# A scan's products placed in four bursts per step, with a second PSUM bank taken from the attention scores

## What was changed

`z2`, `z3` and `z4` no longer stand alone: all products of the scan follow a burst. b1 is followed by `z5` and `z3` of chunk s - 2, b2 by `z4` and `kk`, b3 by `z1`, b4 by `z2`. Bank 3, one of the four for scores, becomes the second bank of the recurrence (`ZB`: `kk` and `z3`); the scores use banks 0 to 2. The count of bursts goes from 4 x 64 + 7 to 4 x 64 + 8. The offset at which ScalarE runs its part of the scan (`due[hh - 4]`) stays.

```diff
-UNITS = ("b1", "z4", "b2", "b3", "z2", "b4", "z3")
-WITHIN = {"z4": 0.3, "z2": 0.6, "z3": 0.6}
+UNITS = ("b1", "b2", "b3", "b4")
...
-    n = 4 * NCH + 7
+    n = 4 * NCH + 8
...
-        Z = v4(ps[:, 7, :])
-        ZQ = ps[:, 7, :].rearrange("p (h k i) -> p h k i", h=4, k=2)
+        ZA, ZB = v4(ps[:, 7, :]), v4(ps[:, 3, :])
+        ZQ = ps[:, 3, :].rearrange("p (h k i) -> p h k i", h=4, k=2)
...
-            for s in range(-1, NCH + 1):
-                scan, carried = s >= 1, 0 <= s - 1 < NCH - 1
-                if s >= 0:
+            for s in range(-1, NCH + 2):
+                if 0 <= s <= NCH:
                     burst1(s)
+                if 0 <= s - 2 < NCH:
+                    z5(s - 2)
+                if 0 <= s - 2 < NCH - 1:
+                    z3(s - 2)
                 yield
+                if 0 <= s <= NCH:
+                    burst2(s)
                 if 0 <= s - 2 < NCH - 1:
                     z4(s - 2)
-                yield
-                if s >= 0:
-                    burst2(s)
                 if s + 1 < NCH:
                     kk(s + 1)
                 yield
                 if 0 <= s < NCH:
                     burst3(s)
-                if scan:
+                if 0 <= s - 1 < NCH:
                     z1(s - 1)
-                yield
-                if scan:
-                    z2(s - 1)
                 yield
                 if s < NCH:
                     burst4(s)
-                if scan:
-                    z5(s - 1)
-                yield
-                if carried:
-                    z3(s - 1)
+                if 0 <= s - 1 < NCH:
+                    z2(s - 1)
                 yield
...
-                    if u == "b2" and s - 2 >= H:
+                    if u == "b4" and s - 2 >= H:
                         norm_rs(s - 2)
...
-                pe.matmul(ps[:, hh % 4, 0:w * 128], kT[g][:, n * 128:(n + 1) * 128], qt[b % 2][:, 0:w * 128],
+                pe.matmul(ps[:, hh % 3, 0:w * 128], kT[g][:, n * 128:(n + 1) * 128], qt[b % 2][:, 0:w * 128],
                           start=True, stop=True).then_inc(a_s, 1)
...
-            for hh in range(4):
+            for hh in range(3):
                 scores(hh)
...
-                if hh + 4 < NH:
-                    scores(hh + 4)
+                if hh + 3 < NH:
+                    scores(hh + 3)
...
-                act.activation(out=pT[hh % NP][:, 0:w], in_=ps[:, hh % 4, 0:w], func=AF.Exp, scale=SCALE).then_inc(a_p, 1)
+                act.activation(out=pT[hh % NP][:, 0:w], in_=ps[:, hh % 3, 0:w], func=AF.Exp, scale=SCALE).then_inc(a_p, 1)
```

More of the change, by code:

```diff
@@ L971, in half_step_of_units @@
         burst += [b * HB + (i + 1) * HB // k - 1 for i in range(k)]
-    units, q = [], 0
-    for s in range(-1, NCH + 1):
[L974 to L983, removed]
+    return [burst[0]] + burst + [burst[-1]] * 3
 def stage_main(c):
@@ L1058, in stage_main @@
         due = collections.Counter(order)
-        start_of = [order[7 * (s + 1)] for s in range(NCH + 1)] + [NH - 1, NH - 1]
+        start_of = [order[4 * (s + 1)] for s in range(NCH + 1)] + [NH - 1, NH - 1]
         due_sp = collections.Counter(start_of[s] + k * (start_of[s + 1] - start_of[s]) // 9 for s in range(NCH + 1) for k in range(9))
@@ L1115, in delta_sp @@
                     load(cc, p)
-            for s in range(NCH + 2):
+            for s in range(NCH + 3):
                 for load, ahead in ((load_eg, 1), (load_bq, 2), (load_gr, 3), (load_kv, 2)):
@@ L1122, in delta_sp @@
                 yield
-                if s - 2 >= H:
-                    store_y(s - 2)
+                if s - 3 >= H:
+                    store_y(s - 3)
             for j in range(2):
@@ L1164, in burst2 @@
                 i.then_inc(p_b2, 1)
[L1166 to L1177, removed]
             def burst3(s):
+                pe.wait_ge(v_l[2], 2 * (s + 1))
                 if s >= 1:
                     pe.wait_ge(v_f, 2 * s)
-                pe.wait_ge(v_l[2], 2 * (s + 1))
                 level(2).then_inc(p_b3, 1)
[L1185 to L1202, removed]
             def burst4(s):
@@ L1213, in burst4, with kk, z1, z2 @@
                 i.then_inc(p_b4, 1)
+            def kk(cc):
+                pe.wait_ge(d_bq[cc % 3], 32 * (cc // 3 + 1))
+                if cc >= 3:
+                    pe.wait_ge(v_sb, 2 * (cc - 3) + 1)
+                    pe.wait_ge(v_st, 2 * (cc - 3) + 1)
+                elif cc >= 1:
+                    pe.wait_ge(v_a0, 2 * cc)
+                    pe.wait_ge(v_in, cc)
+                for h in range(4):
+                    for p in range(2):
+                        i = pe.matmul(ZQ[half(p), h], BQ[cc % 3][:, p, 4 + h, :], BQ[cc % 3][:, p, h:h + 5:4, :], start=True, stop=True)
+                i.then_inc(p_kk, 1)
+            def z1(cc):
+                pe.wait_ge(g_kq, 2 * cc + 1)
+                pe.wait_ge(v_sb, 2 * cc)
+                pe.wait_ge(v_st, 2 * cc)
+                for h in range(4):
+                    for p in range(2):
+                        i = pe.matmul(ZA[half(p), h], kg[cc % 2][:, h, half(p)], Sb[cc % 2][:, way(cc, p), h], start=True, stop=True)
+                i.then_inc(p_z1, 1)
+            def z2(cc):
+                pe.wait_ge(v_z, cc + 1)
+                pe.wait_ge(v_f, 2 * (cc + 1))
+                for h in range(4):
+                    i = pe.matmul(ZA[:, h], Fbd[:, h], zt[:, h], start=True, stop=True)
+                i.then_inc(p_z2, 1)
             def z5(cc):
@@ L1219, in z5 @@
                     for p in range(2):
-                        pe.matmul(Z[half(p), h], IN[cc % 3][half(p), h], vn[half(p), h], start=(h == 0), stop=False)
+                        pe.matmul(ZA[half(p), h], IN[cc % 3][half(p), h], vn[half(p), h], start=(h == 0), stop=False)
                 for h in range(4):
                     for p in range(2):
-                        i = pe.matmul(Z[half(p), h], qg[cc % 2][:, h, half(p)], Sb[cc % 2][:, way(cc, p), h], start=False, stop=(h == 3))
+                        i = pe.matmul(ZA[half(p), h], qg[cc % 2][:, h, half(p)], Sb[cc % 2][:, way(cc, p), h], start=False, stop=(h == 3))
                 i.then_inc(p_z5, 1)
             def z3(cc):
-                pe.wait_ge(v_o, cc + 1)
+                pe.wait_ge(v_a0, 2 * min(cc + 3, NCH))
+                pe.wait_ge(v_in, min(cc + 3, NCH))
                 pe.wait_ge(g_ktl, 2 * (cc + 1))
                 for h in range(4):
-                    i = pe.matmul(Z[:, h], ktl[cc % 2][:, 0, h], vn[:, h], start=True, stop=True)
+                    i = pe.matmul(ZB[:, h], ktl[cc % 2][:, 0, h], vn[:, h], start=True, stop=True)
                 i.then_inc(p_z3, 1)
             def z4(cc):
-                pe.wait_ge(v_sb, 2 * cc + 1)
-                pe.wait_ge(v_st, 2 * cc + 1)
+                pe.wait_ge(v_o, cc + 1)
                 for h in range(4):
-                    i = pe.matmul(Z[:, h], ktl[cc % 2][:, 1, h], vn[:, h], start=True, stop=True)
+                    i = pe.matmul(ZA[:, h], ktl[cc % 2][:, 1, h], vn[:, h], start=True, stop=True)
                 i.then_inc(p_z4, 1)
             pe.wait_ge(a_one, 4)
-            for s in range(-1, NCH + 1):
-                scan, carried = s >= 1, 0 <= s - 1 < NCH - 1
-                if s >= 0:
+            for s in range(-1, NCH + 2):
+                if 0 <= s <= NCH:
                     burst1(s)
+                if 0 <= s - 2 < NCH:
+                    z5(s - 2)
+                if 0 <= s - 2 < NCH - 1:
+                    z3(s - 2)
                 yield
+                if 0 <= s <= NCH:
+                    burst2(s)
                 if 0 <= s - 2 < NCH - 1:
                     z4(s - 2)
-                yield
-                if s >= 0:
-                    burst2(s)
                 if s + 1 < NCH:
@@ L1291, in burst2, with inverse @@
                     level(2)
-                if s >= 1:
-                    for p in range(2):
-                        dve.tensor_copy(Fbd[half(p), :, half(p)], XY[half(p), :, 3]).then_inc(v_f, 1)
+            def inverse(s):
+                for p in range(2):
+                    dve.tensor_copy(Fbd[half(p), :, half(p)], XY[half(p), :, 3]).then_inc(v_f, 1)
             def kk(cc):
@@ L1324, in z1 @@
                 dve.wait_ge(d_kv[cc % 3], 32 * (cc // 3 + 1))
-                dve.tensor_tensor(zt[:], KV[cc % 3][:, 4:8], Z, ALU.subtract).then_inc(v_z, 1)
+                dve.tensor_tensor(zt[:], KV[cc % 3][:, 4:8], ZA, ALU.subtract).then_inc(v_z, 1)
             def z2(cc):
                 dve.wait_ge(p_z2, cc + 1)
-                dve.tensor_tensor(vn[:], Z, col(c.BETA, cc, 128), ALU.mult).then_inc(v_vn, 1)
+                dve.tensor_tensor(vn[:], ZA, col(c.BETA, cc, 128), ALU.mult).then_inc(v_vn, 1)
             def state(cc, p):
@@ L1338, in state @@
                 d = way(cc, p)
-                dve.tensor_tensor(Sb[(cc + 1) % 2][:, d], Sp[:, d], Z, ALU.add).then_inc(v_sb, 1)
```

(23 more changed lines are left out.)

## The computation

```python
def block(qblk):                                   # A: softmax attention, 8 heads, 2 key/value heads
    sc = jnp.einsum('bkgqd,bksd->bkgqs', qblk, kt)
    p = jax.nn.softmax(sc, axis=-1)
    return jnp.einsum('bkgqs,bksd->bkgqd', p, vt)

def step(state, inp):                              # B: gated DeltaNet, per chunk of 64 positions,
    qc, kc, uc, wc, ac, dc = inp                   # both directions, 4 heads
    v_new = uc - jnp.einsum('...cd,...de->...ce', wc, state)
    o = jnp.einsum('...cd,...de->...ce', qc, state) + jnp.einsum('...ij,...je->...ie', ac, v_new)
    state = state * dc[..., None, None] + jnp.einsum('...cd,...ce->...de', kc, v_new)
    return state, o
```

## Where the time went without the edit

| quantity | value |
| --- | --- |
| time, median of 3 runs | 2556.51 us (2551.15 to 2560.06) |
| the profiled execution: time, span of its slowest core | 2552.67 us, 2551.1 us (core 7) |
| spans of the eight cores | 2526.1 to 2551.1 us |
| busy, whole span | TensorE 95%, ScalarE 67%, VectorE 62%, GpSimd 43% |
| 1800 to 1900 us (the stage of the change) | TensorE 100.00 us, ScalarE 86.98, VectorE 66.37, GpSimd 54.37; granted clock 1.00 |

### Its profile

The page is one execution under the profiler, slowest core; times in us unless marked ns, Lnnn a source line. Parts: engine busy times, 40 slices in busy tenths (PEclk is TensorE's granted clock), DMA queues, the critical chain, the costliest instruction groups (busy, mean ns, idle before and its releaser), DMA issues. The chain is left out here.

```text
span 2551.1 us, 87787 instructions; the slowest of 8 cores (2526.1 to 2551.1 us)
## 1 busy us (share of the span) xinstructions
PE 2421.5 (95%) x31134; PEld 1629.8 (64%) x31134; DVE 1581.4 (62%) x2579; ACT 1719.3 (67%) x4086; POOL 1107.1 (43%) x1110
## 2 busy tenths in 40 slices
PE   4899799999999979999999999999999999989998
PEld 2455344565444447788888888788888888864444
DVE  4688577623777725566666666666666666644444
ACT  4687598733444357888888888888888888861222
POOL 5788645405110024555555555555555555410000
PEclk9899899999999989999999999999999999989999
DMA  7754424426111534333332323233333333329873
GB/s 215 198 159 115 117 44 104 103 59 195 64 63 66 135 75 80 73 83 74 85 83 73 85 75 87 66 75 74 74 73 75 72 74 75 96 78 291 281 269 122
DMA packets 319363, 274.81 MB, mean 108 GB/s; under 512 B 163008, under 2 KB 282832, under 8 KB 318688
## 3 DMA queue, kind: packets, MB, share of 16 engines
q1 hardware_dynamic: 304752, 216.12, 33.7%
q0 software_dynamic: 14192, 53.07, 6.6%
HBM read 189.02 MB, written 80.08 MB: 105 GB/s over the span
## 5 line engine op out<-in xcount | busy, mean ns | idle before, releaser
L1606 ACT ACTIVATE sb_pT<-ps 128x384 bf16<-128x384 f32 (+1 forms) x2752 | 1085.3, 522 | 215.3 <-PE ps L1576 210.9
L1576 PE MATMUL ps<-sb_qt,sb_arena 128*128 128x384 bf16 (+1 forms) x2752 | 897.5, 327 | 19.1 <-DMA sb_qt<-qT_s 9.3
L1593 PE MATMUL ps<-sb_arena,sb_pT 128*128 128x129 bf16 x8192 | 912.6, 220 | 1.1 <-DVE sb_yq L1632 0.7
L1593 PEld LDWEIGHTS ps<-sb_arena,sb_pT 128*128 128x128 bf16 x8192 | 692.1, 98 | 179.6 <-issue 6.9
L1576 PEld LDWEIGHTS ps<-sb_qt,sb_arena 128*128 128x128 bf16 x2752 | 269.0, 98 | 43.5 <-issue 18.8
L1277 DVE COPY sb_W<-ps 128x512 f32<-128x512 f32 x192 | 132.8, 692 | 234.1 <-PE ps L1136 233.4
L784 PE MATMUL ps<-sb_hT,sb_wbf 128*128 128x512 bf16 x1024 | 237.3, 379 | 1.1 <-DVE sb_fst L941 1.1
L1136 PE MATMUL ps<-sb_W 64*64 64x128 f32 (+1 forms) x8192 | 215.0, 242 | 1.2 <-issue 1.2
L716 PE MATMUL ps<-sb_hT,sb_wbf 128*128 128x512 bf16 x768 | 185.8, 386 | 16.4 <-PEq L104 11.6
L1136 PEld LDWEIGHTS ps<-sb_W 64*64 64x64 f32 x8192 | 185.9, 133 | 22.3 <-issue 1.9
L871 ACT ACTIVATE sb_sl<-ps 128x512 f32<-128x512 f32 x128 | 76.4, 597 | 156.4 <-PE ps L784 155.8
(11 more groups left out here) (222 smaller groups left out, 4066.0 us busy)
## 6 DMA issues: line engine op xcount, KB each, us to landing
sb_xt<-x SPq DMA_DIRECT2D x64, 512.0 KB, 5.5
sb_arena<-w_in POOLq DMA_DIRECT2D x10, 2048.0 KB, 12.4
szT_s<-sb_fst SPq DMA_DIRECT2D x128, 128.0 KB, 1.8
sb_BQ<-qk_s SPq DMA_DIRECT2D x128, 128.0 KB, 2.2
sb_GR<-gr_s SPq DMA_DIRECT2D x128, 128.0 KB, 3.7
sb_KV<-kv_s SPq DMA_DIRECT2D x128, 128.0 KB, 3.1
sb_EG<-eg_s SPq DMA_DIRECT2D x128, 128.0 KB, 3.4
sb_sz<-szT_s SPq DMA_DIRECT2D x32, 512.0 KB, 8.7
```

The lines of the kernel that those rows point to most:

```text
L1576: pe.matmul(ps[:, hh % 4, 0:w * 128], kT[g][:, n * 128:(n + 1) * 128], qt[b % 2][:, 0:w * 128], start=True, stop=True).then_inc(a_s, 1)
L1593: i = pe.matmul(acc(a), pT[hh % NP][:, hs(a)], vp[g][:, kt, 0:129], start=(kt == 0 and a == 0), stop=(kt == NT - 1 and a == w - 1))
L1606: act.activation(out=pT[hh % NP][:, 0:w], in_=ps[:, hh % 4, 0:w], func=AF.Exp, scale=SCALE).then_inc(a_p, 1)
```

## Timing with the edit

The edit cost 5.9% of the run time.

| quantity | before | after |
| --- | --- | --- |
| ratio to before, 95% interval | 1 | 1.0586 (1.0526 to 1.0647) |
| the same in us, from 2556.5 | 2556.5 | about 2706 |
| the profiled execution: time, span of its slowest core | 2552.67, 2551.1 (core 7) | 2703.4, 2701.8 (core 2) |

The change makes the kernel 5.9% slower.

What follows compares the result with a forecast made beforehand. The prediction took TensorE to bound the stage, with ScalarE's exponentials moving onto the path; 80 + 38 + 15 - 5 = 128 us slower gave 2685 us, 8 times in 10 within 2625 to 2735 us.

Steps and rivals of the forecast that it cites:

- TensorE bounds the stage, its work stays as it is, and about 5 us of waits go: In the stage of the change: TensorE bounds the time with unchanged work; at most about 5 us of waits at lone products vanish.
- With three in flight the half steps of a gap fall to ScalarE's pace, for 80 us: Between two bursts: TensorE waits for ScalarE's exponentials, losing 0.3 us in each gap, 80 us over 264 bursts.
- the m-th new exponential: In a gap between bursts: ScalarE finishes its m-th exponential about 1.0 + 0.38 (m - 1) us after TensorE resumes.
- The decay and the norm, pushed behind the burst, cost 38 + 15 us: ScalarE's scan activations, now after the burst, delay TensorE: decay 0.6 us x 62 = 38 us, norm in 32 chunks some 15.
- The strongest way to the other side: Longer bursts give ScalarE time to catch up, so only lone waits vanish: 2550 us; faster by over 0.3% had chance 0.04.
- The sum: Whole kernel: 80 + 38 + 15 - 5 = 128 us slower, giving 2685 us.
- the other two terms: In the stage: ScalarE's decay and norm behind the burst, 38 + 15 us, and the vanished lone-product waits, minus 5 us.

## Looking back

### Why the prediction was nearly right, and which term was too small

The main cause is the number of scores in flight. With the products in the four bursts and everything else the same, three in flight instead of four cost 129 us (ratios 1.0615 and 1.0109 to the kernel before). In the kernel before, that edit alone cost 123 of the change's 150 us. Two things make up this cost. TensorE falls to ScalarE's pace within each gap between bursts (77 us with the products in the bursts, 69 us with them alone), and ScalarE's part of the scan, at an offset of 4, falls behind the burst (45 and 54 us). The rest of the loss comes from the products' new place.

The table shows where the time lies by trace, in us against the kernel before, one execution of each. A half step holds one score product of TensorE. Of the time from the start of one such product to the start of the next, 0.333 us counts as the half step's own; the rest goes into a column by what stood between the two.

| kernel | nothing between | a burst | a lone product | pauses over 1 us | whole stage |
| --- | --- | --- | --- | --- | --- |
| the change | +156 | +43 | -50 | +5 | +153 |
| the change, ScalarE's part of the scan one exponential earlier | +106 | +42 | -50 | +11 | +109 |
| the change with four in flight (one bank shared by all products) | +9 | +55 | -50 | +6 | +19 |
| before, three in flight | +124 | -3 | -2 | +10 | +129 |
| before, three in flight, ScalarE's part of the scan one exponential earlier | +77 | -5 | -2 | +1 | +71 |

- **TensorE bounds the stage, its work stays as it is, and about 5 us of waits go.** Right. The products of the scan took 43 us more inside the bursts and 50 us less alone, 8 us less in all. Waits went with the lone products, and that outweighs a cost the prediction had not: a 128x128 product between products of smaller tiles takes 0.10 us more than one alone, about 7 us in 64 chunks.
- **With three in flight the half steps of a gap fall to ScalarE's pace, for 80 us.** Right in mechanism, too small in size; this was the mis-sized term. With the decay moved out of the way, the half steps took 106 us more. The prediction put the m-th new exponential at 1.0 + 0.38 (m - 1) us after TensorE resumes. In the trace of after the half step that needs the first one starts at 1.07 us (1805.37 to 1806.44), since the hand-over to TensorE comes on top of the activation's end. Those 0.07 us in each of 264 gaps are 18 us, and 80 + 18 = 98. Of the other 8 us, about as much (9 us) is lost in the changed placement even with four in flight.
- **What the prediction left out here is what a lone product does.** It read one gap without a lone product and charged all gaps alike. While TensorE makes a lone product, ScalarE catches up by up to 0.23 us, and with three in flight a lone product lengthened a gap of 11 half steps by 0.08 us instead of 0.20. So with the products alone the half steps lost only 77 us, and 80 would have fitted there by chance; placing the products in the bursts took this help away and made it 106.
- **The decay and the norm, pushed behind the burst, cost 38 + 15 us.** Right: two activations delayed the next half step by 0.61 us as foreseen, and moving ScalarE's part of the scan one exponential earlier gave 45 us back (1.0586 to 1.0409; 49 us in the half steps of the traces); in the kernel with three in flight and the products alone it gave 54.
- **The strongest way to the other side**, that bursts which hold all products give ScalarE more time to catch up, so that nothing waits, did not come: TensorE's wait for exponentials went from 0.5 to 50.6 us. ScalarE has no score left to work on in a long burst (in the second burst of a chunk it stood idle for 1.59 us against 0.92 before), so time added there is no help to it. Nor had the kernel before much slack. Even there, in the gap from 1808.00 to 1812.03 us, the last half step comes 0.38 us after the one before it:

```profile
1811.23 0.32 PE L1576 MATMUL ps<-sb_qt,sb_arena 128*128 128x384 bf16 x1
...
1811.61 0.32 PE L1576 MATMUL ps<-sb_qt,sb_arena 128*128 128x384 bf16 x1
```

- **The sum** of 2685 us, a ratio of 1.050, was 21 us short of the 2706 us that the measured ratio stands for. By the traces the pace of the half steps was 26 us over its 80, pauses of over 1 us, which the sum had not, were 5 us, and the other two terms came 4 and 3 us lower than forecast; that is 24 us, and the two traces lie 151 us apart against the forecast 128.

What stays open is a part of the 28 us (16 to 40) by which the change stays slower with four in flight. The profiled execution, the fastest of three, was 21 us longer, and the table accounts for 19 of these; but 12 us of its bursts may belong to the shared bank and not to the placement. A variant of the change that keeps four score banks and gives the reference's values was not tried. Nor was it looked into what makes the few pauses of over 1 us differ from run to run.

### What to carry to other kernels

Before a buffer is taken from a ring, add up its lead in time, not in count: here the consumer needs 0.38 us per tile, the producer 0.333 us, and work of 1.2 to 1.9 us comes between. With four tiles only 58 of 2295 half steps fell to the consumer's pace; with three, from the fourth half step on, two thirds of a gap did. Work of the producer that stands between its tiles then costs less than it seems (0.08 us instead of 0.20 here), for the consumer catches up meanwhile; gathered into one long pause, in which the consumer runs dry, it costs its full length. When the depth changes, move everything that was placed by that depth: work that a neighbour engine does "in the pause" stands at an offset equal to the number in flight, and one position late turned it from free into 45 to 54 us. And an engine that shows 97% busy may have lost 10% of its pace; compare counts of instructions or weight loads in equal stretches.

### What the runs showed of the hardware

Short stalls of TensorE are all but invisible in the list of waits: 150 us were lost and 50.6 are listed. With ScalarE's part of the scan one exponential earlier, half steps at 0.38 us instead of 0.333 cost 106 us, and the list has 2.1 us for them (950 to 2300 us):

```profile
PE ps L1557 <- ACT sb_pT L1587: 2.1, 5, 0.9
```

Back to back, 11 exponentials of 128x384 took 4.33 us, that is 0.38 us from one to the next, at 0.51 us on average for one (the page of after). Also, the same 128x128 product of four matmuls costs 0.23 us between matmuls of its own tile shape, and about 0.33 us between matmuls of 64x64 and 128x64 tiles.
